# Mixer transforms split into even and odd tokens, worked off block by block between the units of w_in

## The chip, the cores and the metric

The kernel runs on one NeuronCore of one Trainium2 chip. The metric is the device time of one execution in microseconds (us), and the median of several runs is compared. Traces come from single executions under the hardware profiler.

## What is computed

The reference is a two-layer encoder trunk over two sequences of 256 tokens with 1024 features, in fp32, with shared weights. Each layer is half a SwiGLU block, a mixer and another half SwiGLU block, each behind an RMSNorm. The change concerns the mixer of layer 0 alone. Cut to what matters:

```python
p = xn @ w_in                                    # 1024 -> 2048 features: pool part 512, then x0, x1, v of 512 each
a = pool_mixer(p[..., :512], pool_w, pool_scale) # per group of 128: window mean (2, 4, 8, 16 tokens) minus itself, times a 128x128 matrix
hb = short_conv(p[..., 512:], short_w, short_b)  # 3 taps over the tokens
x0, x1, v = split(hb)
k_f = hyena_filter_fft(...)                      # a filter of 512 taps per feature, made by a small network, in frequencies
yh = (irfft(rfft(v * x1, n=512) * k_f)[:256] + (v * x1) * bias) * x0
return concat([a, yh]) @ w_out
```

## The kernel before, in words

Activations lie with features on the 128 partitions and the 512 tokens of both sequences along the free dimension. A matmul of the model is made exact by splitting each operand into a high part in fp32r and the low rest: three matmuls of 512 columns (`three`, lines 1241 to 1246) for each of 8 chunks of 128 input features. Such a group of 24 matmuls, for 128 output features, is a *unit*; one chunk of it is a *step* here. Unit (i, j) of a phase has its weights' high part made by ScalarE (`split_high`, line 470) and the low part by VectorE (`split_low`, line 482), into two buffers that alternate. `ahead` (line 428) says that the split called at unit (i, j) is the one for two units later, and ScalarE's split waits until the unit that used the buffer before is done. `split(i, j)` in the text below is this call, so split(i, 2) makes the weights of unit (i+1, 0).

Phase `w_in` is 4 blocks of 4 units. Block i gives 128 features each of v, x1, x0 and of the pool part. VectorE takes a unit's result out of PSUM times the norm's factor, ScalarE applies the middle tap, VectorE the two outer taps (lines 901 and 904), and the product u = v * x1 goes to `up`. After each block TensorE (PE) turns u with four transposes (`turn_u`, line 1360), and after the first block it makes the filter's time values (line 1521), for which ScalarE's `decays` and VectorE's `filter_in_time` give the decay and the sums. GpSimd adds up the pool windows (lines 1633 to 1644).

Behind the last block come, with no units between: the filter's frequencies (line 1541), 256 odd frequencies of u as cosine and sine sums (1553), the products with the filter's frequencies (VectorE 1224, GpSimd 1649 and 1651), the pool mixing (1560), the transform back (1569), the gate by x0 and the split of the mixer's result into high and low part `ah` and `al` (1228 to 1235). Then phase `w_out`, 8 units, reads `ah` and `al`. These transforms are fp32 matmuls, not split.

The order of each engine's work is written out by hand, engine by engine, and semaphores hold the engines together. Every engine takes its instructions strictly in that order. Weights are loaded by DMA from the SP queue (line 358), the mixer's constants by seven DMAs from ScalarE's queue at the start of w_in (lines 774 to 780).

Of the kernel before, what the change touches and what calls it, by code (L numbers as in the profile page):

```python
# [21 lines left out]
ALU = mybir.AluOpType  # L22
# [26 lines left out]
PROW = SEQ + 2 * PAD  # L49
MAGIC = 1.5 * 2.0 ** 23  # L50
# [142 lines left out]
def build_trunk(nc, a, y_prompt, y_sample):  # L193
# [11 lines left out]
    with ExitStack() as ctx:  # L205
# [44 lines left out]
        def weights(st, buf, n=1):  # L250
# [5 lines left out]
        dft = sb("dft", [P, 2, 2, NFREQ], where=own)  # L256
        idft = sb("idft", [P, 4, SEQ], where=own)
        icnt = sb("icnt", [P, 4, SEQ], where=own)
        kf = sb("kf", [P, 2, 2, HW], where=own)
# [3 lines left out]
        up = sb("up", [P, TOK], where=own)  # L263
        poolw = sb("poolw", [P, 4, P], where=own)
        inner = ExitStack()
        decay, filt = sb("decay", [P, 2, 2, HW], where=inner), sb("filt", [P, 2, 2, HW], where=inner)
        inner.close()
        spec = sb("spec", [P, NSEQ, 2, 2, HW], where=own)
        inner = ExitStack()
        absd, hsum = sb("absd", [P, 2 * HW], where=inner), sb("hsum", [P, 2, HW], where=inner)  # L270
        hdif, ut = sb("hdif", [P, 2, HW], where=inner), sb("ut", [P, TT, HW], where=inner)
        hbias, fwo = sb("hbias", [1, HW], where=inner), sb("fwo", [HID, 2 * HW], where=inner)
        inner.close()
# [37 lines left out]
        kf_mm, kf_done, u_mm, prod_done, spec_done = (sem("kf_mm"), sem("kf_done"), sem("u_mm"), sem("prod_done"),  # L311
                                                      sem("spec_done"))
        mix_mm, inv_mm, gated, ah_done, al_done = (sem("mix_mm"), sem("inv_mm"), sem("gated"), sem("ah_done"),
                                                   sem("al_done"))
# [23 lines left out]
        def unit_source(ph, i, j):  # L338
            if ph.name == "w_in":
                return w_in[bass.ds((3 - j) * KH + i, 1)]  # L340
# [178 lines left out]
        def _(act):  # L519
# [19 lines left out]
            def evacuate(ph, i, j):  # L539
                if ph.name in NEXT_NORM:  # L540
                    residual(ph, i, j, NEXT_NORM[ph.name])
                elif ph.name == "w_in":
                    if j < 3:
                        at = (2 - j) * KH + i
                        dst = x0[:, bass.ds(i, 1), :] if j == 2 else ua[j][:, :]
                        act.wait_ge(evac, ph.group(i, j) + 1 + EVAC_CREDIT)
                        settle(act)
                        act.activation(dst, ga[j % 2][:, :], ACT.Identity, bias=col(V_SB + at),
                                       scale=col(V_SW + 3 * KH + at)).then_inc(conv_done, 1)
                    else:  # L550
                        act.wait_ge(ut_mm, i + 1)
                        settle(act)
                        act.activation(ut[:, :, bass.ds(i * P, P)], bank[7][:, :].rearrange("p (t c) -> p t c", t=TT),
                                       ACT.Copy).then_inc(ut_done, 1)

# [214 lines left out]
            for ph in phases:  # L770
                if ph.name == "w_in":
# [7 lines left out]
                    act.dma_start(idft[:, :, :], a["c_dft"][:, 1].rearrange("p a b m -> p (a b) m")).then_inc(mix_in, 16)  # L779
                    act.dma_start(icnt[:, :, :], a["c_dft"][:, 2].rearrange("p a b m -> p (a b) m")).then_inc(mix_in, 16)  # L780
# [11 lines left out]
                def decays():  # L792
                    act.wait_ge(mix_in, 16 * 7)
                    act.activation(absd[:, :], absd[:, :], ACT.Abs).then_inc(dec_done, 1)
                    act.wait_ge(dec_done, 1)
                    for t in range(2):
                        act.activation(decay[:, t, :, :].rearrange("p a c -> p (a c)"), absd[:, :], ACT.Exp,
                                       scale=cst[:, C_T + t:C_T + t + 1]).then_inc(dec_done, 1)

                phase_loop(act, ph, main_body(ph), after_first=decays if ph.name == "w_in" else None)  # L800
                if ph.name == "w_in":
                    for n in range(4):
                        act.wait_ge(kf_mm, n + 1)
                        act.activation(kf[:, n // 2, n % 2, :], bank[4 + n][:, :], ACT.Copy).then_inc(kf_done, 1)
                    for g in range(4):
                        act.wait_ge(mix_mm, g + 1)
                        act.activation(ah[:, g, :], bank[g][:, :], ACT.Copy,
                                       scale=col(V_PSCALE + g)).then_inc(ah_done, 1)
                    for c in range(KH):
                        act.wait_ge(gated, c + 1)  # L810
                        act.activation(ah[:, 4 + c, :], x0[:, c, :], ACT.Copy).then_inc(ah_done, 1)
# [4 lines left out]
        def _(dve):  # L816
# [68 lines left out]
            def evacuate(ph, i, j):  # L885
                if ph.name == "w_in":
                    if j == 3:
                        scaled(ph, i, j, ppad[:, bass.ds(i, 1), :, PAD:PAD + SEQ].rearrange("p o s t -> p (o s) t"), 3,
                               "p (s t) -> p s t")
                        return  # L890
                    n = 3 * i + j
                    src = ga[j % 2]
                    if not isinstance(n, int) or n > 0:
                        dve.wait_ge(tap_done, 2 * n)
                    scaled(ph, i, j, src[:, :], j)
                    dst = x0[:, bass.ds(i, 1), :] if j == 2 else ua[j][:, :]
                    dst = dst.rearrange("p o (s t) -> p (o s) t", s=NSEQ) if j == 2 else dst.rearrange("p (s t) -> p s t", s=NSEQ)
                    src = src[:, :].rearrange("p (s t) -> p s t", s=NSEQ)
                    at = (2 - j) * KH + i
# [7 lines left out]
                    if j == 1:  # L907
                        dve.wait_ge(tap_done, 2 * n + 2)
                        dve.tensor_tensor(up[:, :], ua[0][:, :], ua[1][:, :], ALU.mult).then_inc(u_done, 1)
                else:  # L910
                    d = out_chunk(ph, i, j)
                    b = unit_bank(ph, i, j)
                    dve.wait_ge(unit_done, ph.unit(i, j) + 1 + UNIT_CREDIT)
                    out = x[:, bass.ds(d, 1), :]
                    dve.scalar_tensor_tensor(out=out, in0=bank[b][:, :], scalar=1.0, in1=x[:, bass.ds(d, 1), :],
                                             op0=ALU.mult, op1=ALU.add).then_inc(evac, 1)
                    residual_low(NEXT_NORM[ph.name], d, j % 2)
# [257 lines left out]
            for ph in phases:  # L1175
# [13 lines left out]
                def filter_in_time():  # L1189

                    for t in range(2):
                        for half in range(2):
                            n = 2 * t + half
                            dve.wait_ge(filt_mm, n + 1)
                            dve.wait_ge(dec_done, 2 + t)
                            dve.scalar_tensor_tensor(out=filt[:, t, half, :], in0=decay[:, t, half, :], scalar=0.05,
                                                     in1=bank[4 + n][:, :], op0=ALU.add, op1=ALU.mult)\
                               .then_inc(filt_done, 1)
                    dve.wait_ge(filt_done, 4)
                    dve.memset(filt[0:1, 0, 1, :], 0.0).then_inc(filt_done, 1)  # L1200
                    dve.wait_ge(filt_done, 5)
                    dve.tensor_tensor(hsum[:, :, :], filt[:, :, 0, :], filt[:, :, 1, :], ALU.add).then_inc(filt_done, 1)
                    dve.tensor_tensor(hdif[:, :, :], filt[:, :, 0, :], filt[:, :, 1, :], ALU.subtract)\
                       .then_inc(filt_done, 1)
                    dve.wait_ge(filt_done, 7)

                    dve.tensor_tensor(hsum[0:1, 0, :], hsum[0:1, 0, :], hbias[:, :], ALU.add).then_inc(filt_done, 1)

                phase_loop(dve, ph, main_body(ph), after_first=filter_in_time if ph.name == "w_in" else None)
                if ph.name == "w_in":  # L1210

                    dve.wait_ge(kf_done, 4)
                    dve.wait_ge(tap_done, 6 * KH)
                    for n in range(4):
                        s, m = n // 2, n % 2
                        part = [ga[0], ua[0]] if n % 2 == 0 else [ga[1], ua[1]]
# [534 lines left out]
```

## Time and profile before

| | us |
|---|---|
| median of 3 runs (lowest to highest) | 1864.13 (1860.33 to 1865.4) |
| the profiled execution, device time | 1859.85 |
| its span, first to last instruction | 1858.1 |
| PE busy in the span | 1848.1 (99%) |
| VectorE, ScalarE, GpSimd busy | 1310.8 (71%), 819.9 (44%), 292.3 (16%) |

The profile shows one execution. Busy time of an engine says how much it had to do, not whether anybody waited for it; the chain of waits, followed back from the last instruction, says what set the end. An fp32 matmul appears as two records, an fp32r matmul as one, and records of PE overlap, so the time from one start to the next is what a matmul costs.

### The profile page before, as it was taken

The numbers are of one execution on the slowest core, as the hardware profiler recorded it, in microseconds if no ns is written. First come the engines' busy times: TensorE is split into PE (matmuls) and PEld (weight loads), VectorE is DVE, ScalarE is ACT, GpSimd is POOL, SyncE is SP. The second block draws the span as 40 slices with busy tenths as digits, with TensorE's granted clock in tenths as the row PEclk, the third lists the DMA queues.
The fourth block names the chain that finished last, engine by engine and source line by source line (L and its number), as shares of the span: only waits on it lengthen the run. The fifth ranks groups of instructions, "written<-read, shape, count | busy, mean of one in ns | idle before, by whom it ended". The sixth has DMA issues, their size and how long they took to land.

```text
span 1858.1 us, 26529 instructions
## 1 busy us (share of the span) xinstructions
PE 1848.1 (99%) x10116; PEld 1581.6 (85%) x10116; DVE 1310.8 (71%) x2086; ACT 819.9 (44%) x1344; POOL 292.3 (16%) x247
## 2 busy tenths in 40 slices
PE   9999999999999999999999999999999999999999
PEld 7898988977688988989889898898777788989889
DVE  7686865975466867768767686686776666868666
ACT  5343443643244433435534343465655543433333
POOL 0210401203301203102021130111111002104011
PEclk9999999999999999999999999999999999999999
DMA  5244236632032222348323223662222232332356
GB/s 186 75 142 119 91 114 173 166 127 91 23 114 102 102 97 86 114 123 229 102 74 131 91 91 114 181 156 86 70 80 79 74 114 74 113 110 90 111 159 162
DMA packets 79737, 210.70 MB, mean 113 GB/s; under 512 B 15144, under 2 KB 28105, under 8 KB 79626
## 3 DMA queue, kind: packets, MB, share of 16 engines
q1 hardware_dynamic: 56800, 182.48, 28.6%
q0 software_dynamic: 9216, 16.78, 5.3%
q10 hardware_dynamic: 13610, 9.93, 1.9%
q8 instruction: 73, 1.20, 0.3%
q14 instruction: 38, 0.31, 0.1%
HBM read 190.29 MB, written 3.93 MB: 105 GB/s over the span
## 4 chain that ended last, share of the span: by engine, by line
PE 98%; DVE 1%; ACT 0%; DMA 0%; issue 0%; SPq 0%; ACTq 0%; DVEq 0%
PE bank L1290 25%; PE bank L1292 25%; PE bank L1291 25%; PE bank L1242 6%; PE bank L1245 5%; PE bank L1246 5%; PE bank L1402 1%; PE bank L1569 1%; PE bank L1553 1%; PE bank L1415 1%; PE bank L1393 1%; PE bank L1423 0%; PE bank L1541 0%; PE bank L1382 0%; DMA x<-in_x_tokens 0%; PE bank L1345 0%
## 5 line engine op out<-in xcount | busy, mean ns | idle before, releaser
L1290 PE MATMUL bank<-xh,whr 128*128 128x512 f32 x1408 | 551.5, 392 | 2.3 <-DVE wlr L466 1.0
L1291 PE MATMUL bank<-xl,whr 128*128 128x512 f32 x1408 | 549.1, 390 | 0.0
L1292 PE MATMUL bank<-xh,wlr 128*128 128x512 f32 x1408 | 549.0, 390 | 0.0
L457 ACT ACTIVATE whr<-rest 128x512 fp32r<-128x512 f32 (+1 forms) x445 | 273.2, 616 | 455.4 <-PE bank L1292 445.5
L466 DVE TENSOR_TENSOR wlr<-rest,whr 128x512 fp32r<-128x512 f32 (+1 forms) x445 | 323.3, 730 | 124.5 <-ACT whr L457 121.7
L1290 PE MATMUL bank<-hsh,whr 128*128 128x256 f32 x1232 | 349.1, 283 | 0.4 <-issue 0.3
L1291 PE MATMUL bank<-hsl,whr 128*128 128x256 f32 x1232 | 348.6, 283 | 0.0
L1292 PE MATMUL bank<-hsh,wlr 128*128 128x256 f32 x1232 | 348.6, 283 | 0.0
L1290 PEld LDWEIGHTS bank<-xh,whr 128*128 128x128 f32 x1408 | 265.1, 188 | 60.0 <-issue 2.1
L1292 PEld LDWEIGHTS bank<-xh,wlr 128*128 128x128 f32 x1408 | 265.0, 188 | 55.7
L1291 PEld LDWEIGHTS bank<-xl,whr 128*128 128x128 f32 x1408 | 265.1, 188 | 55.4 <-issue 1.0
L457 ACT ACTIVATE whr<-raw_area 128x512 fp32r<-128x512 f32 (+1 forms) x243 | 147.6, 608 | 238.7 <-PE bank L1292 233.8
L1290 PEld LDWEIGHTS bank<-hsh,whr 128*128 128x128 f32 x1232 | 236.3, 192 | 1.4 <-DVE wlr L466 0.5
L1291 PEld LDWEIGHTS bank<-hsl,whr 128*128 128x128 f32 x1232 | 236.4, 192 | 0.5
L1292 PEld LDWEIGHTS bank<-hsh,wlr 128*128 128x128 f32 x1232 | 236.4, 192 | 0.0
L466 DVE TENSOR_TENSOR wlr<-raw_area,whr 128x512 fp32r<-128x512 f32 (+1 forms) x243 | 173.1, 715 | 61.8 <-ACT whr L457 60.4
L976 DVE SCALAR_TENSOR_TENSOR x<-bank,x 128x256 f32<-128x256 f32 (+1 forms) x288 | 146.3, 508 | 5.3 <-PE bank L1292 3.7
L928 DVE TENSOR_TENSOR ga<-bank,rbc 128x512 f32<-128x512 f32 x88 | 60.8, 691 | 77.6 <-PE bank L1292 77.5
L1242 PE MATMUL bank<-xh,whr 128*128 128x512 f32 x256 | 103.5, 404 | 0.0
L1588 POOL TENSOR_TENSOR raw_area<-raw_area 128x384 f32<-128x384 f32 (+1 forms) x14 | 17.3, 1235 | 527.1 <-DMA raw_area<-in_ffn_w_down 527.1
L1245 PE MATMUL bank<-xl,whr 128*128 128x512 f32 x256 | 100.0, 391 | 0.0
L1246 PE MATMUL bank<-xh,wlr 128*128 128x512 f32 x256 | 99.8, 390 | 0.0
(188 smaller groups left out, 2114.6 us busy)
## 6 DMA issues: line engine op xcount, KB each, us to landing
rest<-in_ffn_w_up SPq DMA_DIRECT2D x62, 512.0 KB, 4.7
rest<-in_ffn_w_gate SPq DMA_DIRECT2D x61, 512.0 KB, 3.8
rest<-in_ffn_w_down SPq DMA_DIRECT2D x54, 512.0 KB, 4.6
raw_area<-in_ffn_w_gate SPq DMA_DIRECT2D x26, 512.0 KB, 3.7
raw_area<-in_ffn_w_up SPq DMA_DIRECT2D x26, 512.0 KB, 4.7
raw_area<-in_ffn_w_down SPq DMA_DIRECT2D x26, 512.0 KB, 4.6
raw_area<-in_w_qkv SPq DMA_DIRECT2D x24, 512.0 KB, 3.4
rest<-rest POOLq DMA_DIRECT2D x38, 256.0 KB, 4.6
```

Source lines behind the costliest of these rows:

```text
L457: act.activation(whr[:, at:at + st.kb, :].rearrange("p k c -> p (k c)"), weights(st, buf)[:, 0, :], ACT.Copy).then_inc(high, 1)
L466: dve.tensor_tensor(wlr[:, at:at + st.kb, :].rearrange("p k c -> p (k c)"), weights(st, buf)[:, 0, :], whr[:, at:at + st.kb, :].bitcast(F3 ...
L928: dve.tensor_tensor(ga[st.tiles % 2][:, :], bank[st.bank][:, :], rbc[:, :], ALU.mult).then_inc(evac, 1)
L976: dve.scalar_tensor_tensor(out=out, in0=src, scalar=0.5 * sign, in1=out, op0=ALU.mult, op1=ALU.add)\
L1242: pe.matmul(out, wh[w][:, k, :], hi[:, at, :], start=start, stop=False)
L1245: pe.matmul(out, wh[w][:, k, :], lo[:, at, :], start=False, stop=False)
L1246: return pe.matmul(out, wl[w][:, k, :], hi[:, at, :], start=False, stop=stop)
L1290: pe.matmul(out, whr[:, at, :], hi, start=start, stop=False, skip_group_check=onto)
L1291: pe.matmul(out, whr[:, at, :], lo, start=False, stop=False, skip_group_check=onto)
L1292: return pe.matmul(out, wlr[:, at, :], hi, start=False, stop=stop, skip_group_check=onto)
L1393: last = pe.transpose(bank[2 if h % 2 else 6][:, k * SEQ + t * P:k * SEQ + (t + 1) * P], sc[:, h, t, k * P:(k + 1) * P], ident)
L1402: last = pe.matmul(bank[7][a_ * HD:(a_ + 1) * HD, s * SEQ:(s + 1) * SEQ], vs[:, 2 * s + k, a_ * HD:(a_ + 1) * HD], pt[:, h % 2, k, :], sta ...
```

## The change

With tokens split into even and odd ones, the 256 frequencies pair up: frequency m and frequency 255 - m have the same sum over the even tokens and opposite sums over the odd ones (for the sine sums the other way round). So only 128 frequencies are multiplied out, for even and odd tokens apart, and the two halves are their sum and difference. The same is done with the filter and, on the way back, with the even and odd output tokens. The matrices `dft` and `idft` become half as large. The whole mixer work of a block of 128 features then runs between the units of the next blocks, in `w_in_run` of each engine in place of the generic loops; only the last block's way back and pool mixing fall into the first units of w_out, whose chunks are taken in the order 3, 2, 1, 4, 5, 0, 6, 7. Within a block the pool part is now unit 2 and x0 unit 3, and the pooling groups go from window 16 down to window 2. `hooks={k: ...}` runs work on PE ahead of step k of a unit.

```diff
 PE, after
+    unit(ph, 0, 0, waits=[(xl_done, chunk_base(norm) + k + 1) for k in range(KD)])
+    unit(ph, 0, 1, hooks={1: lambda: norm_mean(norm)})
+    unit(ph, 0, 2, hooks={4: filters})
+    unit(ph, 0, 3)
+    for i in range(1, KH):
+        if i == 1:
+            unit(ph, 1, 0, hooks={2: filter_frequencies, 6: lambda: turn_u(0)})
+            unit(ph, 1, 1, hooks={2: lambda: frequencies(0), 5: lambda: pool_mm(0)})
+        else:
+            unit(ph, i, 0, hooks={4: lambda: inverse(i - 2)})
+            unit(ph, i, 1, hooks={5: lambda: pool_mm(i - 1)})
+        unit(ph, i, 2)
+        last = {7: lambda: inverse(KH - 2)} if i == KH - 1 else {}
+        unit(ph, i, 3, hooks={1: lambda: turn_u(i), 4: lambda: frequencies(i), **last})
+    order = [3, 2, 1, 4, 5, 0, 6, 7]
+    unit(ph, 0, 0, waits=parts, ks=order[:5], order=order, hooks={2: lambda: pool_mm(KH - 1)})
+    unit(ph, 0, 1, ks=order[:5], order=order, hooks={1: lambda: inverse(KH - 1)})
+    for j in range(2):
+        unit(ph, 0, j, waits=parts, ks=order[5:], order=order)
...
+def filter_frequencies():
+    pe.wait_ge(filt_done, 8)
+    for n in range(4):
+        q, cs = n // 2, n % 2
+        pe.matmul(bank[4 + n][:, :], dft[:, cs, q, :], (hdif if cs else hsum)[:, q, :], start=True, stop=True).then_inc(kf_mm, 1)
+def turn_u(i):
+    pe.wait_ge(u_done, 2 * (i + 1))
+    pe.wait_ge(*((pool_al, i) if i else (kf_odd, 2)))
...
+def frequencies(i):
+    pe.wait_ge(ut_done, i + 1)
+    pe.wait_ge(*((wide_done, 2 * i) if i else (kf_done, 2)))
+    for q in range(2):
+        for cs in range(2):
+            last = pe.matmul(bank[4 + q][:, cs * SEQ:(cs + 1) * SEQ], dft[:, cs, q, :],
+                             ut[:, q, :, :].rearrange("p s c -> p (s c)"), start=True, stop=True)
+def inverse(c):
+    pe.wait_ge(spec_done, 2 * (c + 1))
...
+            for cs in range(2):
+                last = pe.matmul(bank[6][:, at:at + P], spec[c % 2][:, q, NSEQ * cs + s, :], idft[:, q, cs, :], start=cs == 0, stop=cs == 1)
 VectorE, after
+    split(0, 0); norm_factor(NORM_OF["w_in"]); split(0, 1)
+    take(0, 0); take(0, 1); sums_cleared(NORM_OF["w_in"]); taps(0, 0); taps(0, 1); product(0)
+    filter_in_time()
+    split(0, 2); to_pool(0); split(0, 3); take(0, 3); taps(0, 3); filter_in_frequency()
+    for i in range(1, KH):
+        if i > 1: gate_with(i - 2)
+        split(i, 0); take(i, 0)
+        if i > 1: products(i - 1)
+        taps(i, 0)
+        if i == 1: frequencies(0); products(0)
+        take(i, 1); split(i, 1); taps(i, 1); product(i); product_sums(i - 1)
+        if i > 1: conv_low(i - 2)
+        if i == 1: spectra(0)
+        split(i, 2); to_pool(i)
+        if i > 1: spectra(i - 1)
+        pool_low(i - 1)
+        if i == KH - 1: frequencies(i); products(i)
+        split(i, 3); take(i, 3)
+        if i < KH - 1: taps(i, 3); frequencies(i)
+    i = KH - 1
+    product_sums(i); spectra(i); gate_with(i - 1); taps(i, 3); pool_low(i); conv_low(i - 1); gate_with(i); conv_low(i)
...
+def frequencies(i):           # 2 ops of 512: sum and difference of even and odd terms, from PSUM
+def products(i):              # 2 ops of 1024: with the filter's real and imaginary parts
+def product_sums(i):          # 2 ops of 512
+def spectra(i):               # 2 ops of 512, spec = t1 sum and difference
+def pool_low(i):
+    dve.wait_ge(pool_ah, i + 1)
+    dve.scalar_tensor_tensor(out=al[:, g, :], in0=bank[7][:, :], ...).then_inc(pool_al, 1)
 ScalarE, after
+    block 0: split(0, 0); norm_std; decays(); split(0, 1); conv(0, 0); conv(0, 1); split(0, 2); split(0, 3); conv(0, 3)
+    block 1: filter_odd_terms(); tokens_first(0); split(1, 0); conv(1, 0); odd_terms(0); pool_high(0); split(1, 1); ...
+    later:   conv_high(i - 2); split(i, 0); conv(i, 0); pool_high(i - 1); split(i, 1); conv(i, 1); split(i, 2);
+             tokens_first(i); odd_terms(i); split(i, 3); conv(i, 3)
 GpSimd, after
+    for i in range(KH): g = KH - 1 - i; pool.wait_ge(evac, ph.group(i, 2) + 1 + EVAC_CREDIT); ...
-    for n in range(4): ... pool.tensor_tensor(spec[:, s, 0, m, :], ...); pool.tensor_tensor(spec[:, s, 1, m, :], ...)
```

The engines' orders are written here in one line per stretch; calls and names are those of the diff.

## Rows read from the trace of the kernel before

**Rows 1.** The page, part 4: share of the chain of waits by engine.
```profile
PE 98%; DVE 1%; ACT 0%; DMA 0%; issue 0%; SPq 0%; ACTq 0%; DVEq 0%
```
**Rows 2.** Stretches: length, busy us (instructions) of each engine; last block, transforms.
```profile
437.40:460.10 22.70, 22.70 (x104) 18.53 (x103) 14.16 (x17) 6.70 (x8) 6.16 (x5) 1.00 0.24 73
460.10:497.90 37.80, 37.80 (x122) 22.75 (x121) 19.99 (x28) 8.57 (x13) 17.89 (x14) 1.00 0.07 26
```
**Rows 3.** Chain of waits in order of time: start, us, what (records merged).
```profile
389.09 2.77 PE bank L1521 x6
391.88 1.12 PE bank L1521 x2
...
460.17 6.87 PE bank L1541 x16
467.04 13.73 PE bank L1553 x32
480.77 3.43 PE bank L1560 x8
484.20 13.81 PE bank L1569 x64
...
1264.96 0.89 PE bank L1423 x8
```
**Rows 4.** Timeline of PE behind a turn of u: start, duration, what.
```profile
437.42 0.48 PE L1242 MATMUL bank<-xh,whr 128*128 128x512 f32 x1
437.74 0.40 PE L1245 MATMUL bank<-xl,whr 128*128 128x512 f32 x1
```
**Rows 5.** Timeline of ScalarE and VectorE: splits in block 2 of w_in.
```profile
420.94 1.06 ACT L480 ACTIVATE whr<-raw_area 128x1024 fp32r<-128x1024 f32 x1 [4.37 <-PE bank L1246]
...
426.38 1.06 ACT L480 ACTIVATE whr<-raw_area 128x1024 fp32r<-128x1024 f32 x1 [1.52 <-PE bank L1246]
...
427.48 1.23 DVE L489 TENSOR_TENSOR wlr<-raw_area,whr 128x1024 fp32r<-128x1024 f32 x1 [0.81 <-ACT whr L480]
```
**Rows 6.** Timeline of VectorE: filter in time, first and last; products.
```profile
395.35 2.48 DVE L1196 SCALAR_TENSOR_TENSOR filt<-decay,bank 128x512 f32<-128x512 f32 x4 [1.65 <-ACT decay L797]
...
400.91 0.68 DVE L1207 TENSOR_TENSOR hsum<-hsum,hbias 1x512 f32<-1x512 f32 x1
...
468.89 1.29 DVE L1224 TENSOR_TENSOR spec<-bank,kf 128x512 f32<-128x512 f32 x2 [4.95 <-PE bank L1553]
```
**Rows 7.** Groups by line and form, VectorE: busy us, mean ns, idle before.
```profile
L1228 DVE SCALAR_TENSOR_TENSOR al<-bank,small,ah 128x512 fp32r<-128x512 f32 x4 | 3.0, 751 | 0.6 <-ACT ah L807 0.3
```
**Rows 8.** Timeline of VectorE and GpSimd while pool windows are added, block 3.
```profile
444.84 0.82 DVE L901 SCALAR_TENSOR_TENSOR ua<-ga,small,ua 128x510 f32<-128x510 f32 x1 [0.89 <-ACT ua L548]
...
445.19 1.61 POOL L1644 TENSOR_TENSOR ppad<-win,ppad 128x512 f32<-128x512 f32 x1
...
445.69 1.65 DVE L904 SCALAR_TENSOR_TENSOR ua<-ga,small,ua 128x510 f32<-128x510 f32 x1
```
**Rows 9.** DMA from 377 to 378 us, ScalarE's queue: packets, MB, share.
```profile
q10 hardware_dynamic: 23, 0.05, 11.6%
```
**Rows 10.** Timeline of ScalarE in block 0 and at its end.
```profile
377.87 1.06 ACT L480 ACTIVATE whr<-raw_area 128x1024 fp32r<-128x1024 f32 x1 [3.29 <-PE bank L1246]
...
391.73 1.04 ACT L794 ACTIVATE absd<-absd 128x1024 f32<-128x1024 f32 x1
...
394.09 2.19 ACT L797 ACTIVATE decay<-absd,small 128x1024 f32<-128x1024 f32 x2
```
**Rows 11.** Timeline of PE at the kernel's start and behind its longest idle.
```profile
10.28 0.80 PE L1290 MATMUL bank<-xh,whr 128*128 128x512 f32 x1 [0.56 <-DVE xl L853]
...
14.26 0.40 PE L1290 MATMUL bank<-xh,whr 128*128 128x512 f32 x1
...
1462.26 1.47 PE L1402 MATMUL bank<-pt,vs 128*64 128x256 f32 x8 [1.97 <-ACT pt L707]
...
1464.00 0.40 PE L1245 MATMUL bank<-ol,whr 128*128 128x512 f32 x1
```

More of the change, by code:

```diff
@@ L790, in _ @@
                     continue
[L792 to L800, printed above, removed]
-                if ph.name == "w_in":
[L802 to L811, printed above, removed]
+                if ph.name == "w_in":
+                    w_in_run(ph)
+                else:
+                    phase_loop(act, ph, main_body(ph))
             act.wait_ge(y_out, 32 * KD)
@@ L885, in evacuate, with w_in_run, split, take @@
             def evacuate(ph, i, j):
[L886 to L899, printed above, removed]
+                if ph.name in NEXT_NORM:
+                    d = out_chunk(ph, i, j)
+                    b = unit_bank(ph, i, j)
+                    dve.wait_ge(unit_done, ph.unit(i, j) + 1 + UNIT_CREDIT)
+                    out = x[:, bass.ds(d, 1), :]
+                    dve.scalar_tensor_tensor(out=out, in0=bank[b][:, :], scalar=1.0, in1=x[:, bass.ds(d, 1), :],
+                                             op0=ALU.mult, op1=ALU.add).then_inc(evac, 1)
+                    residual_low(NEXT_NORM[ph.name], d, j % 2)
+            def w_in_run(ph):
+                def split(i, j):
+                    split_low(dve, *ahead(ph, i, j, i == KH - 1))
+                def take(i, j):
+                    n = CONVS * i + CONV_OF[j]
+                    if n >= 2:
+                        dve.wait_ge(tap_done, 2 * (n - 1))
+                    scaled(ph, i, j, ga[n % 2][:, :], j)
+                def taps(i, j):
+                    at, n = CONV_AT[j] + i, CONVS * i + CONV_OF[j]
+                    dst = x0[:, i, :] if j == 3 else ua[j][:, :]
+                    src, dst = (view.rearrange("p (s t) -> p s t", s=NSEQ) for view in (ga[n % 2][:, :], dst))
                     dve.wait_ge(conv_done, n + 1)
@@ L906, in evacuate, with product @@
                                              op0=ALU.mult, op1=ALU.add).then_inc(tap_done, 1)
[L907 to L917, printed above, removed]
+                def product(i):
+                    dve.wait_ge(tap_done, 2 * (CONVS * i + 1) + 2)
+                    if i:
+                        dve.wait_ge(ut_mm, i)
+                    v, x1 = (t[:, :].rearrange("p (s t q) -> p q s t", s=NSEQ, q=2) for t in ua)
+                    for q in range(2):
+                        dve.tensor_tensor(up[:, q, :, :], v[:, q, :, :], x1[:, q, :, :], ALU.mult).then_inc(u_done, 1)
@@ new lines, in to_pool, with filter_in_time @@
+                def to_pool(i):
+                    scaled(ph, i, 2, ppad[:, KH - 1 - i, :, PAD:PAD + SEQ], 2, "p (s t) -> p s t")
+                def filter_in_time():
+                    for t in range(2):
+                        for half in range(2):
+                            n = 2 * t + half
+                            dve.wait_ge(filt_mm, n + 1)
+                            dve.wait_ge(dec_done, 2 + t)
+                            dve.scalar_tensor_tensor(out=filt[:, t, half, :], in0=decay[:, t, half, :], scalar=0.05,
+                                                     in1=bank[4 + n][:, :], op0=ALU.add, op1=ALU.mult)\
+                               .then_inc(filt_done, 1)
+                    dve.wait_ge(filt_done, 4)
+                    dve.memset(filt[0:1, 0, 1, :], 0.0).then_inc(filt_done, 1)
+                    dve.wait_ge(filt_done, 5)
+                    dve.tensor_tensor(hsum[:, :, :], filt[:, :, 0, :], filt[:, :, 1, :], ALU.add).then_inc(filt_done, 1)
+                    dve.tensor_tensor(hdif[:, :, :], filt[:, :, 0, :], filt[:, :, 1, :], ALU.subtract)\
+                       .then_inc(filt_done, 1)
+                    dve.wait_ge(filt_done, 7)
+                    dve.tensor_tensor(hsum[0:1, 0, :], hsum[0:1, 0, :], hbias[:, :], ALU.add).then_inc(filt_done, 1)
@@ new lines, in pool_low @@
+                def pool_low(i):
+                    g = KH - 1 - i
+                    dve.wait_ge(pool_ah, i + 1)
+                    dve.scalar_tensor_tensor(out=al[:, g, :], in0=bank[7][:, :], scalar=col(V_PSCALE + g),
+                                             in1=ah[:, g, :].bitcast(F32), op0=ALU.mult, op1=ALU.subtract)\
+                       .then_inc(pool_al, 1)
+                split(0, 0)
+                norm_factor(NORM_OF["w_in"])
+                split(0, 1)
+                take(0, 0)
@@ new lines, in w_in_run @@
+                take(0, 1)
+                sums_cleared(NORM_OF["w_in"])
+                taps(0, 0)
+                taps(0, 1)
+                product(0)
+                filter_in_time()
+                split(0, 2)
+                to_pool(0)
+                split(0, 3)
+                take(0, 3)
+                taps(0, 3)
+                filter_in_frequency()
+                for i in range(1, KH):
+                    if i > 1:
+                        gate_with(i - 2)
+                    split(i, 0)
+                    take(i, 0)
+                    if i > 1:
+                        products(i - 1)
+                    taps(i, 0)
+                    if i == 1:
+                        frequencies(0)
+                        products(0)
+                    take(i, 1)
+                    split(i, 1)
+                    taps(i, 1)
+                    product(i)
+                    product_sums(i - 1)
+                    if i > 1:
+                        conv_low(i - 2)
+                    if i == 1:
+                        spectra(0)
+                    split(i, 2)
+                    to_pool(i)
+                    if i > 1:
+                        spectra(i - 1)
+                    pool_low(i - 1)
+                    if i == KH - 1:
+                        frequencies(i)
+                        products(i)
+                    split(i, 3)
+                    take(i, 3)
+                    if i < KH - 1:
+                        taps(i, 3)
+                        frequencies(i)
@@ L919, in ffn_run @@
+                i = KH - 1
+                product_sums(i)
+                spectra(i)
+                gate_with(i - 1)
+                taps(i, 3)
+                pool_low(i)
+                conv_low(i - 1)
+                gate_with(i)
+                conv_low(i)
             def ffn_run(ph):
@@ L1187, in _ @@
                     continue
[L1189 to L1207, printed above, removed]
@@ L1260, in bank_read, with unit @@
                 return evac, ph.group(i, j) - look + EVAC_CREDIT
-            def unit(ph, i, j, waits=None, hooks={}, ks=None):
+            def unit(ph, i, j, waits=None, hooks={}, ks=None, order=None):
                 w = split_place(ph, i, j)[0]
@@ L1280, in unit @@
                         pe.wait_ge(*waits[k])
-                    last = three(bank[b][:, :], w, k, b, hi, lo, k, start=k == 0, stop=k == ph.kt - 1,
-                                 between=after if k == ph.kt - 1 else None)
-                if ks[-1] == ph.kt - 1:
+                    last = three(bank[b][:, :], w, k, b, hi, lo, k, start=k == order[0], stop=k == order[-1],
+                                 between=after if k == order[-1] else None)
+                if ks[-1] == order[-1]:
                     last.then_inc(unit_done, 1)
@@ L1496, in _ @@
                     continue
-                def first(ph=ph, name=name):
-                    if name in NORM_OF:
-                        norm = NORM_OF[name]
-                        unit(ph, 0, 0, waits=[(xl_done, chunk_base(norm) + k + 1) for k in range(KD)])
-                        unit(ph, 0, 1, hooks={1: lambda: norm_mean(norm)})
-                        rest = range(2, ph.per)
-                    else:
-                        if name == "w_o":
-                            attention(PAIRS, False, True, False)
-                            rest = range(2, ph.per)
-                        else:
-                            unit(ph, 0, 0, waits=[(al_done, k + 1) for k in range(KD)])
-                            rest = range(1, ph.per)
-                    for j in rest:
-                        unit(ph, 0, j)
-                    if name == "w_in":
-                        turn_u(0)
-                        pe.wait_ge(mix_in, 16 * 7)
-                        for n in range(4):
-                            t, half = n // 2, n % 2
-                            if n == 3:
-                                pe.wait_ge(ut_done, 1)
-                            pe.matmul(bank[4 + n][:, :], h3[:, t * P:(t + 1) * P], fwo[:, half * HW:(half + 1) * HW],
-                                      start=True, stop=True).then_inc(filt_mm, 1)
@@ L1524, in body @@
-                def body(i, last, ph=ph, name=name):
+                if name == "w_in":
+                    w_in_run(ph)
+                    continue
+                if name == "w_o":
+                    attention(PAIRS, False, True, False)
+                for j in range(2, ph.per):
+                    unit(ph, 0, j)
+                with pe.Fori(1, ph.iters) as i:
                     for j in range(ph.per):
                         unit(ph, i, j)
-                    if name == "w_in":
-                        turn_u(i)
```

307 lines of the change are left out of this document (185 added, 122 removed).

## The prediction, made before the changed kernel was run

> **What bounds the kernel now.** The page's chain of waits comes first: 98% of the span is work of TensorE (PE) [rows 1], so another engine's work counts only where PE waits for it. The table by stage comes next: PE is busy for all 22.7 us of the last block of w_in and for all 37.8 us between w_in and w_out, while VectorE (DVE) has 20.0 of the latter and GpSimd 17.9 [rows 2]. So the transforms between the two phases are no chain of waits but plain fp32 matmul time, and the chain in time order says whose: 16 records for the filter's frequencies, 32 for those of u, 8 for the pool mixing, 64 for the way back, and in block 0 the filter's time values [rows 3]. A matmul taken away there is a gain, unless PE meets a wait that it does not have now.
>
> **PE work.** A 512-column fp32 matmul is two records of 0.43 us.
> - Filter values, 4 matmuls: 2.77 + 1.12 = 3.89 now [rows 3], with a short wait in it; 8 records of 0.43 = 3.43 after, inside unit (0,2).
> - Filter frequencies: 6.87 now; 4 matmuls in place of 8, so 3.43.
> - Frequencies of u: 13.73 now. After, per block 4 matmuls of 256 columns. The way back now has that shape: 13.81 / 32 = 0.43 each [rows 3], so 1.73 per block, 6.9 in all.
> - Pool mixing: 3.43, unchanged, but spread over four places.
> - Way back: 13.81 now. After, per block 8 matmuls of 128 columns, each with its own weights. The nearest row is attention's 4 such matmuls in 0.89 [rows 3]: 1.78 per block, 7.1 in all. Bounds: 0.11 each, half that row (a gain of 3.6 more), and 0.43 each as now (6.7 worse); I take the row, which has the same size and type.
> - Four transposes per block stay.
> Removed 17.4. Against it stand 13 new places where PE turns from a unit's matmuls to fp32 and back: the first matmul after such a place takes 0.32 until the next one starts [rows 4] instead of 0.23, a unit's 5.44 us over its 24 matmuls [rows 5], so some 0.1 each, 1.2 in all. PE work: -16.2 us.
>
> **What moves along.** The seven constant loads of ScalarE's queue stay where they are, two of them half as large (0.5 MB less). SP issues the same weight loads behind the same waits. GpSimd loses its 8 sums and takes the pooling groups in the opposite order. DVE loses 16 products and gets, per block, frequencies (2 ops of 512), products (2 of 1024), sums and spectra (4 of 512), all between the units. Prices: an op of 512 takes 0.69, or 0.6 until the next [rows 6], a scalar_tensor_tensor 0.75 [rows 7]; one of 1024 1.23, or 1.15 [rows 5]. That is 6 x 0.6 + 2 x 1.15 = 5.9 per block, and the gate, its low part and the pool's low part (2.0), which stood behind w_in: some 8 us on top of 14.2 [rows 2], in a block of PE work of 22 + 5 us. It fits; the order in which DVE gets to it is what matters. No row shows a DVE op that reads every second element (product, gate): between the usual price and twice it; I take the usual one, and the double costs 0.8 where DVE is late.
>
> **New waits.** A unit takes 5.44 us and ScalarE's split starts when the unit two before is done [rows 5]; one of a unit's 8 steps is 0.68.
>
> *Turns of u.* The turn in unit (i,3) comes after one step, and for i >= 1 waits for `pool_low(i-1)`, which frees its bank. On DVE that instruction stands behind split(i,2) and to_pool(i), and these wait for the end of unit (i,2); everything of PE is queued behind the turn. Counted from that end, for i = 2 and 3: ScalarE's split 1.1, DVE's split 1.15, to_pool 0.65, first spectrum op 0.65, second 0.65, pool_low 0.75, wake-up 0.05: 5.0. To it comes GpSimd: its first window op starts when to_pool is done, just as DVE runs two ops on SBUF tiles. The rows show what then happens: a GpSimd op waited for a DVE op, ran 1.14 us, and the next DVE op, 0.75 by itself, took 1.65 [rows 8]; so the second spectrum op waits one GpSimd op, 1.1. Sum 6.1, less the step of 0.68 that PE had: a wait of 5.4 us, twice. The Trainium skill, SBUF — State Buffer, section Who interferes with whom, has it that a DVE instruction with two SBUF inputs shares a port with a GpSimd instruction that reads SBUF and that one blocks the other whole; without that rule each wait would be 4.3. Bounds: 4.2 to 6.5.
>
> For i = 1 spectra(0) stand ahead of split(1,2), and with products(0) they make DVE late: from the end of unit (1,1) it has 0.7 left of products(0), then take 0.6, split 1.15, taps 1.5, product 0.8, sums 1.2, spectra 1.3 = 7.25, against 5.44 + 1.1 when the split could start. So 0.7 + 1.1 + 1.15 + 0.65 + 0.75 + 0.05 - 0.68 = 3.7 us; bounds 2.9 and 5.
>
> *Weights of unit (1,0).* DVE makes their low part after the whole filter_in_time. The chain starts with the constants: their last bytes came in the microsecond from 377 [rows 9]; with 0.5 MB less I take 376.0. Behind them stand, now ahead of split(0,1) on ScalarE, the decays: 391.73 to 396.28, 4.55 us [rows 10]. Then split 1.1, and on DVE split 1.15, two takes 1.25, memset 0.5, taps 3.05, product 0.8, filter_in_time 6.2 (395.35 to 401.6 [rows 6]), split 1.15: 395.8. PE had unit (0,1) done at 377.8 [rows 10], then has (0,2) and (0,3) and the filter values, 2 x 5.44 + 3.5: 392.2. A wait of 3.6 us; bounds 0 (constants 2 us earlier, and each DVE op a little shorter) and 6.
>
> *Into w_out.* Until inverse(3) PE has 7 steps and a pool matmul, 5.8 us; DVE needs split 1.1 + 1.15, take 0.6, sums 1.2, spectra 1.35 = 5.4. The last low part comes 5.5 us later, PE asks for it after 1.8 + 5 x 0.68 = 5.2. Unit (0,2)'s weights can be split only 3 steps, 2.0 us, before PE wants them and need 2.3. Together 0.5; bounds 0 and 3.
>
> **Sum.** -16.2 + 3.6 + 3.7 + 5.4 + 5.4 + 0.5 = +2.4 us. The profiled execution took 1859.85 (span 1858.1, 1.75 around it), so 1862.2 by it; the median of the runs is 4.3 higher, so 1866 for a median. The gain of the matmuls is given back as waits of PE.
>
> **Rivals.**
> 1. *The waits are at their floor and the small matmuls cheap.* For it: DVE is busy 14.2 of 22.7 [rows 2], and if it is never late and GpSimd does not collide, the waits are 0 + 2.9 + 4.2 + 4.2 + 0 = 11.3; with way-back matmuls at 0.11 the work falls by 19.8. Against it: the turn's wait is tied to a unit's end and can't be shorter. -8.5 us, 1856.
> 2. *The clock falls in the waits.* At the start of the kernel 9 matmuls from 10.28 to 14.26 came 0.44 apart, after half a microsecond of idle PE; from then on they come at 0.23 [rows 5, 11]: TensorE's 1.2 and its 2.4 GHz. One such stretch costs 9 x 0.21 = 1.9. The longest idle time that this trace has at the upper level, 2.0 us, leaves the matmuls behind it at 0.40 [rows 11], so for waits of 3.6 to 5.4 the trace doesn't decide. Falls after two to four of the waits: +2.4 + 3.8 to 7.6, so 1870 to 1874, slower from the second fall on. The Trainium skill, TensorE: Matmul & The Clock Gate, section HAM oscillation, has such falls in idle gaps between bursts of matmuls; by that rule this rival is what happens in at least the two long waits.
> 3. *DVE becomes late in every block.* Its order is strict, and in blocks 2 and 3 it reaches split(i,2) by my count at 6.4 us after unit (i,1), with 0.15 to spare. A delay before it goes whole into the turn's wait: two ops at double price for their stride (0.8), two collisions with GpSimd (0.9 each [rows 8]), some 2.6 in three blocks: +7.8, 1874. Against it: GpSimd's windows end before most of this work.
>
> **Numbers.** Forecast 0.49, first rival 0.17, second 0.20, third 0.14. What this measurement can tell from no change is about 0.3%, 5.6 us. The forecast's own range, 1860 to 1871, lies nearly all within that; the first rival is faster, the other two mostly slower: faster 0.18, same 0.47, slower 0.35. The range of 1856 to 1876 takes in the bounds of the waits and most of the rivals.
>
> **What would show it.** In the profile after: the first transpose of blocks 1 to 3 with an idle time of 3 to 6 us, released by DVE's write of `al`; the first matmul of unit (1,0) idle some 3 us, released by `wlr`; PE's share of the chain lower by about 1%, with DVE and ScalarE in its place; the stretch from the start of w_in to the end of w_out as long as before, within a few us; the way-back records near 0.11 each; matmuls 0.23 apart right behind each wait (the clock stays) or 0.43 (rival 2). A turn that doesn't wait, or a unit (1,0) that starts on time, would make the forecast wrong on the fast side; late splits in other units, on the slow side.

## The result, and the profile after

The changed kernel took 1875.27 us (median of 5 runs, 1873.63 to 1880.12) against 1864.13 for the kernel before: a ratio of 1.0078, with a 95% interval of 1.0064 to 1.0091. It is slower by 0.8%, where no change was forecast; the time lies just inside the stated range. The profiled execution took 1875.11 (span 1873.3).

The first view is the table by stretch, once for each kernel, cut at the same two instructions: from the first matmul of `w_in` to the matmul that takes the mean for the norm in the unit behind w_out. Columns are length, then busy us (instructions) of PE, weight loads, VectorE, ScalarE, GpSimd, then granted TensorE clock, DMA share and GB/s. Before:

```profile
365.70:547.52 181.82, 181.80 (x750) 139.33 (x750) 110.95 (x139) 63.50 (x81) 35.40 (x27) 1.00 0.27 91
```

After:

```profile
366.66:561.22 194.56, 173.79 (x743) 138.13 (x743) 126.17 (x161) 65.03 (x83) 25.98 (x19) 0.95 0.24 83
```

This stage holds 12.7 of the 15.2 us by which the spans differ. The rest lies in stages that the change doesn't touch: 1.0 ahead of it and 1.5 behind it, where the clock fell once in layer 1's attention (last section). PE was busy for the whole stage before. After, it is busy 8.0 us less and idle 20.8 us, and its granted clock is 0.95. Two things are thus to be explained: the idle time, and why matmul work that should fall by 16.2 fell by 8.0 only.

The waits of PE in the changed kernel (what waited, on what; us in all, times, longest) give the idle time: three turns of u, two late weights, one way-back matmul.

```profile
PE bank L1548 <- DVE al L1062: 14.3, 3, 5.2
PE bank L1404 <- DVE wlr L498: 5.8, 2, 5.4
PE bank L1569 <- DVE x L1052: 0.6, 1, 0.6
```

The share of the chain by engine, where PE had 98% [rows 1], shows the same:

```profile
PE 90%; DVE 5%; DMA 2%; issue 1%; ACT 1%; SPq 0%; ACTq 0%; DVEq 0%; POOLq 0%
```

The chain in order of time (start, us, what) shows where it leaves PE. The first part runs to the first matmul of unit (1,0), the second to the turn of block 2 and what stands behind it.

```profile
370.75 8.39 DMA icnt<-in_c_count
379.17 1.06 ACT absd L588
...
381.54 2.19 ACT decay L591 x2
383.73 0.95 ACT whr L489
384.77 1.23 DVE wlr L498
...
391.46 2.49 DVE filt L993 x4
...
397.62 1.22 DVE wlr L498
398.88 0.80 PE bank L1404
...
408.15 0.44 PE bank L1548 x4
...
457.06 1.23 DVE wlr L498
458.29 0.60 DVE ppad L940
458.88 2.09 DVE spec L1045 x2
460.98 0.68 DVE al L1062
461.79 1.09 PE bank L1548 x4
462.87 0.43 PE bank L1404
...
466.29 0.43 PE bank L1408
466.71 1.86 PE bank L1557 x8
468.57 0.23 PE bank L1404
...
504.95 1.78 PE bank L1569 x16
```

Until 398.88 PE waits for a chain that began with the load of the last of the constants, issued 28 us earlier: decays, split of unit (0,3), filter in time, then the low part of unit (1,0)'s weights. The turn of block 2 waits for split, `ppad`, two spectra and the pool's low part, in VectorE's written order.

Behind that wait PE is slow: four transposes take 1.09, where block 0's turn (408.15), which waited for nothing, took 0.44, and nine matmuls follow at 0.43 until 466.71, then 0.23 again. The granted clock from 461.79 to 466.71 is 0.50, TensorE's 1.2 GHz in place of 2.4. PE's timeline (start, us, what, idle before) shows slow matmuls behind each of the four waits. Behind that of block 1 they do not come at once: the turn (428.06) and the matmuls up to 428.98 still run at the upper clock (1.00 from 428.06 to 429.20), and the slow ones follow some 1.3 us behind the wait's end.

```profile
398.88 0.80 PE L1404 MATMUL bank<-xh,whr 128*128 128x512 f32 x1 [5.39 <-DVE wlr L498]
...
428.06 0.63 PE L1548 MATMUL bank<-small,up 128*128 128x128 f32 x4 [3.85 <-DVE al L1062]
...
428.98 0.39 PE L1408 MATMUL bank<-xh,wlr 128*128 128x512 f32 x1
...
429.54 0.63 PE L1407 MATMUL bank<-xl,whr 128*128 128x512 f32 x1
...
461.79 1.09 PE L1548 MATMUL bank<-small,up 128*128 128x128 f32 x4 [5.24 <-DVE al L1062]
...
496.25 1.09 PE L1548 MATMUL bank<-small,up 128*128 128x128 f32 x4 [5.24 <-DVE al L1062]
```

### The profile page after: what moved, and what is told of

Its sections match the earlier page's. It is cut to its first block, busy times and chain, and to the rows that moved or that the text cites. A ratio compares the mean times of both kernels' runs of the same rounds, so it can differ in the third digit from the quotient of the medians.

```text
span 1873.3 us, 26434 instructions
## 1 busy us (share of the span) xinstructions
PE 1839.7 (98%) x10108; PEld 1579.2 (84%) x10108; DVE 1326.1 (71%) x2108; ACT 821.3 (44%) x1346; POOL 283.6 (15%) x239
## 4 chain that ended last, share of the span: by engine, by line
PE 90%; DVE 5%; DMA 2%; issue 1%; ACT 1%; SPq 0%; ACTq 0%; DVEq 0%; POOLq 0%
PE bank L1453 24%; PE bank L1454 24%; PE bank L1455 24%; PE bank L1404 5%; PE bank L1407 4%; PE bank L1408 4%; DMA rest<-rest 1%; PE bank L1636 1%; PE bank L1627 1%; PE bank L1649 1%; DVE wlr L498 1%; ACT whr L489 1%; DMA icnt<-in_c_count 0%; DVE ga L940 0%; PE bank L1657 0%
```

## The experiments

The theory behind all of them: the 12.7 us by which the stage got longer are PE's idle time in four places and a slow clock behind each of them, less the matmul gain. The rivals are that the matmul gain is smaller than computed, or that the waits are not made by VectorE's order but lie deeper. Of six runs, four came with one series of the kernel before (median 1862.8 of 14 runs), two with another (1863.55 of 11). Ratios are to the kernel before; intervals are 95%.

**The pool's low part earlier.** In blocks 1 to 3, VectorE frees the bank for the turn one unit earlier.

```diff
                     split(i, 1)
+                    pool_low(i - 1)
                     taps(i, 1)
...
-                    pool_low(i - 1)
                     if i == KH - 1:
```

> Alone against the changed kernel: VectorE's pool_low(i-1) stands right behind split(i,1) instead of behind to_pool(i). Theory (the loss is PE idle in the turns' waits, 14.3 us, plus slow matmuls behind those waits, some 6.8 us): the turns of blocks 1 to 3 wait for nothing, matmuls behind them come 0.23 apart, and the time falls by 17 to 22 us, from 1875 to 1853 to 1858. Rival (VectorE has too much to do between the units): the waits turn up elsewhere, as late splits or late spectra, and the time falls by less than 10 us, to 1865 or more. The wait of 5.4 us before unit (1,0) stays in both.

Measured: 1854.4 us (1853.15 to 1857.51), ratio 0.9953 (0.9941 to 0.9966). The same stage, and then PE's waits in it:

```profile
368.32:542.34 174.02, 167.85 (x743) 133.65 (x743) 126.94 (x161) 64.90 (x83) 28.32 (x19) 0.98 0.28 92
```

```profile
PE bank L1404 <- DVE wlr L498: 5.1, 2, 4.7
PE bank L1569 <- DVE x L1052: 0.7, 1, 0.7
PE bank L1548 <- DVE up L981: 0.4, 1, 0.4
```

Two of the turns' three long waits are gone and one has 0.4 left; one wait of 4.7, that for unit (1,0)'s weights, stays. The stage is 20.5 us shorter than after the change: 14.6 of idle time (0.7 of it at the wait that stays, 5.39 there and 4.67 here) and 5.9 of busy time with the same 743 matmuls. One instruction's place turned the change from a loss into a gain.

**PE kept busy in the waits.** The waits stay; 5 fp32 matmuls whose result nobody reads run ahead of unit (1,0), and 4 ahead of each turn of blocks 1 to 3. `filled_turn(i)` is `filler(4, 4)` and then `turn_u(i)`; the waits that keep the banks of the fillers free are left out here.

```diff
+                def filler(b, count):
+                    for _ in range(count):
+                        pe.matmul(bank[b][:, :], mean_of[:, :], sqacc[:, :], start=True, stop=True)
...
+                        filler(0, 5)
                         unit(ph, 1, 0, hooks={2: filter_frequencies, 6: lambda: turn_u(0)})
...
-                    unit(ph, i, 3, hooks={1: lambda: turn_u(i), 4: lambda: frequencies(i), **last})
+                    unit(ph, i, 3, hooks={1: lambda: filled_turn(i), 4: lambda: frequencies(i), **last})
```

> The changed kernel with idle PE filled: 5 fp32 matmuls of 512 columns (0.43 us per record, two records each, 4.3 us) ahead of unit (1,0) and 4 (3.4 us) ahead of each turn of blocks 1 to 3, into PSUM banks that are free, results unused. No wait gets shorter. Theory (the clock falls because PE idles, and that costs 8 us on top of the waits): matmuls behind all four places come 0.23 apart, the mean granted clock is 1.000, and the time falls by 6 to 9 us, to 1866 to 1869. Rival (the slow matmuls come from the mixture of fp32 and fp32r work, not from idling, or the filling makes the waits longer): slow matmuls stay, the time stays at 1875 or rises.

Measured: 1868.71 us (1865.79 to 1869.7), ratio 1.0027 (1.0017 to 1.0036). The stage, and the stretch around block 2's turn:

```profile
367.03:553.24 186.21, 180.74 (x777) 138.77 (x777) 126.17 (x161) 65.06 (x83) 26.04 (x19) 1.00 0.25 86
...
428.00:462.00 34.00, 32.19 (x145) 25.13 (x144) 20.93 (x27) 9.08 (x11) 8.94 (x7) 1.00 0.18 63
```

The same stretch of the changed kernel without fillers:

```profile
428.00:462.00 34.00, 28.71 (x127) 23.44 (x128) 20.92 (x27) 9.07 (x11) 8.00 (x7) 0.92 0.22 75
```

The clock is 1.00 in place of 0.95, and the stage 8.4 us shorter although PE has 17 more matmuls. These are 34 records of 0.43, 14.6 us; without them it is busy 166.1, and the changed kernel's 173.8 thus hold some 7.6 us of slow clock. A short wait remained and left the clock up:

```profile
458.34 0.63 PE L1548 MATMUL bank<-small,up 128*128 128x128 f32 x4 [1.81 <-DVE al L1062]
```

This is the run that separates the wait from the clock: VectorE's order is untouched, and the time still falls. It also speaks against the rival that mixing fp32 with fp32r matmuls makes them slow, as the mixture stayed.

**The weights of unit (1,0) earlier.** VectorE splits them ahead of the filter in time, ScalarE makes the decays after the two middle taps, and the filter's work on PE moves to later steps.

```diff
-                filter_in_time()
                 split(0, 2)
+                filter_in_time()
...
-                        decays()
...
                     conv(i, 1)
+                    if i == 0:
+                        decays()
...
-                        unit(ph, 1, 0, hooks={2: filter_frequencies, 6: lambda: turn_u(0)})
-                        unit(ph, 1, 1, hooks={2: lambda: frequencies(0), 5: lambda: pool_mm(0)})
+                        unit(ph, 1, 0, hooks={5: filter_frequencies, 7: lambda: turn_u(0)})
+                        unit(ph, 1, 1, hooks={3: lambda: frequencies(0), 6: lambda: pool_mm(0)})
```

> Alone against the changed kernel: VectorE makes the weights of unit (1,0) ahead of filter_in_time, ScalarE the decays behind the first two convolutions, and the filter's frequencies, the first turn and the first frequencies of u come some steps later. The turns' waits stay. Theory: the wait of 5.4 us before unit (1,0) and the slow matmuls behind it (1.5 us) go, 1875 falls to 1867 to 1870. Rival (the filter's chain from the constants on is too long for block 1 wherever the weights stand): the wait moves to the filter's frequencies or the first turn, and less than 3 us are gained.

Measured: 1870.01 us (1867.48 to 1873.2), ratio 1.0038 (1.0026 to 1.0051), the upper end of what was expected. The stage, and the waits for `al`:

```profile
365.28:553.95 188.67, 172.68 (x743) 137.42 (x743) 126.34 (x161) 64.94 (x83) 26.84 (x19) 0.95 0.25 85
```

```profile
PE bank L1549 <- DVE al L1063: 14.9, 3, 5.2
```

The first wait is gone; the turns' waits are as before or a little longer (4.46 in block 1 instead of 3.85). The stage is 5.9 us shorter: 4.8 of idle time and 1.1 of busy time.

**Both moves.** The edits of the first and third experiment together.

> Both edits, pool_low early and the weights of unit (1,0) early. Theory: all four waits and all slow matmuls go, 20.7 + 8.3 = 29 us less than the changed kernel, 1844 to 1849; that is the 16 us of fp32 matmul work below the kernel before, about 1.008 to 1.011 times as fast as it. Rival (VectorE's load between the units is the limit): some waits remain and it stays above 1855, level with the kernel before or a little faster.

Measured: 1849.53 us (1844.83 to 1852.98), ratio 0.9921 (0.9907 to 0.9934): faster than both kernels, though half a microsecond above the expected range. The stage and PE's waits:

```profile
368.13:535.93 167.80, 166.17 (x742) 132.26 (x742) 127.41 (x161) 64.76 (x83) 29.22 (x19) 1.00 0.28 96
```

```profile
PE bank L1570 <- DVE x L1053: 0.7, 1, 0.7
PE bank L1405 <- DVE wlr L498: 0.4, 1, 0.4
PE bank L1549 <- DVE up L982: 0.4, 1, 0.4
```

Against the changed kernel the single moves took 20.5 and 5.9 us off the stage, both together 26.8, so they add up. Here the matmul gain stands by itself: PE is busy 166.17 at full clock, 15.6 less than the 181.80 before. That rules out the rival that the matmuls gained too little, and since both moves only reorder, the other one too.

**GpSimd kept off VectorE.** In blocks 2 and 3 the pool windows wait until the spectra of the block before are written.

```diff
                 pool.wait_ge(evac, ph.group(i, 2) + 1 + EVAC_CREDIT)
+                if i >= 2:
+                    pool.wait_ge(spec_done, 2 * i)
```

> The changed kernel, but GpSimd starts the pool windows of blocks 2 and 3 only when VectorE's two spectra ops ahead of pool_low are done. Theory (the second spectra op waits for a GpSimd op that reads SBUF): the pair of spectra ops in blocks 2 and 3 takes 1.29 us as in block 1 instead of 2.17, the turns' waits of blocks 2 and 3 fall from 5.24 to 4.4 us, the time by 1.7 us, to 1873 or 1874. Rival (the pair is slow for another reason, its operands or the PSUM reads around it): 2.17 and 5.24 stay.

Measured: 1875.82 us (1874.39 to 1876.43), ratio 1.0066 (1.0051 to 1.008). The timelines of VectorE and GpSimd around the two spectra of block 2, first in the changed kernel, where GpSimd's first window starts between them, then VectorE's here:

```profile
458.80 2.17 DVE L1045 TENSOR_TENSOR spec<-t 128x512 f32<-128x512 f32 x2
...
459.03 1.40 POOL L1803 TENSOR_TENSOR win<-ppad 128x542 f32<-128x542 f32 x1 [25.53 <-DVE ppad L940]
```

```profile
459.06 1.28 DVE L1045 TENSOR_TENSOR spec<-t 128x512 f32<-128x512 f32 x2
```

The pair takes 0.89 less, and both long waits are that much shorter, as PE's timeline of this run shows for block 2 (second line):

```profile
427.56 1.09 PE L1548 MATMUL bank<-small,up 128*128 128x128 f32 x4 [3.85 <-DVE al L1062]
...
461.15 1.09 PE L1548 MATMUL bank<-small,up 128*128 128x128 f32 x4 [4.35 <-DVE al L1062]
```

```profile
366.77:560.57 193.80, 175.60 (x743) 139.34 (x742) 124.41 (x161) 65.07 (x83) 24.70 (x19) 0.94 0.25 83
```

But the time did not come down. By the stage, PE is idle 18.2 instead of 20.8 us (0.8 of that at the first wait, which the edit doesn't touch) and busy 1.8 longer with the same matmuls. Part of that lies where the edit does nothing: in block 1, behind the same wait of 3.85, the stretch from the turn to the first matmul behind the frequencies took 6.43 here and 5.67 in the changed kernel. So the cost of a fall differs by 0.8 at one and the same place, nearly half of what this edit was to bring. In blocks 2 and 3 that stretch took 6.70 and 6.84 instead of 6.43 and 6.27, so 0.3 and 0.6 of the 0.9 gained at each wait went into slow matmuls. The collision with GpSimd is shown, its worth in time isn't.

**The pool's low part ahead of the spectra.** In blocks 2 and 3, a smaller move than the first one.

```diff
                     if i > 1:
+                        pool_low(i - 1)
                         spectra(i - 1)
-                    pool_low(i - 1)
+                    else:
+                        pool_low(0)
```

> The changed kernel, but in blocks 2 and 3 pool_low stands ahead of the two spectra ops, still behind to_pool. By the chain of the turn's wait (spectra 2.1 us less) the waits of blocks 2 and 3 fall from 5.24 to 3.1 us, 4.2 us in all; the wait of block 1, 3.85, stays. What is open is the clock: if a wait of 3.1 us still sends it down, the time falls by 4 us, to 1871; if the clock holds there, the turns and steps behind are at full pace too, another 5 us, to 1866.

Measured: 1868.59 us (1867.99 to 1873.8), ratio 1.0037 (1.0025 to 1.005), between the two answers. The stage, and PE behind block 2's turn:

```profile
366.70:554.56 187.86, 171.98 (x742) 136.77 (x742) 127.43 (x161) 65.03 (x83) 26.02 (x19) 0.96 0.25 86
```

```profile
458.92 0.93 PE L1550 MATMUL bank<-small,up 128*128 128x128 f32 x4 [3.14 <-DVE al L1062]
...
462.59 0.40 PE L1409 MATMUL bank<-xl,whr 128*128 128x512 f32 x1
```

A wait of 3.14 still brings the clock down, so the theory that a wait somewhat shorter would leave it up falls. The slow stretch ends sooner, though: 3.7 us behind the turn's start, against 4.9 in the changed kernel (461.79 to 466.71). PE is idle 4.9 us less, of which 0.7 again is at the first wait.

**The stages side by side.** Idle is length less busy; slow is busy time above the 166.2 of the run with both moves (for the fillers, less their 14.6).

| kernel | stage | idle | slow | waits of over 3 us |
|---|---|---|---|---|
| after | 194.6 | 20.8 | 7.6 | 4 |
| pool's low part earlier | 174.0 | 6.2 | 1.7 | 1 |
| PE kept busy | 186.2 | 5.5 | 0 | 0 |
| weights earlier | 188.7 | 16.0 | 6.5 | 3 |
| both moves | 167.8 | 1.6 | 0 | 0 |
| GpSimd later | 193.8 | 18.2 | 9.4 | 4 |
| low part ahead of spectra | 187.9 | 15.9 | 5.8 | 4 |

Every run with a wait of over 3 us in this stage has slow matmuls, on average 1.5 to 2.4 us for each such wait; the two runs without one have a granted clock of 1.00 over the stage.

## Why the prediction was wrong

The forecast was -16.2 of PE work and +18.6 of waits. Measured: -15.6, +20.8, and +7.6 that the sum did not have: +12.8.

- **The step that failed: the clock in the waits.** The sum took every matmul behind a wait at full speed, and left the fall to the second rival with 0.20, because the longest idle time in the trace of before was 2.0 us [rows 11]. The rival is what happened, and at all four waits. Its price, 1.9 us for each fall, was right on average (7.6 / 4), which is partly luck: taken against the run with fillers (4.07 us from the turn to the first matmul behind the frequencies, 5.67, 6.43 and 6.27 in the changed kernel), the three turns cost 1.6, 2.4 and 2.2. The upper end of the rival's times, 1874, is 1.3 us from the median. The Trainium skill, TensorE: Matmul & The Clock Gate, section HAM oscillation, has such falls in idle gaps between bursts; this trace agrees in all four (granted clock 0.92 over the 34 us around block 2's turn, 1.00 with the gap filled). The choice was the mistake: a trace that doesn't reach such waits was read as if it spoke for the upper level, and the forecast should have taken the price of the fall into its sum. Even the wait of 2.0 us that the trace did have says little: the same one brought the clock down in the profile of the changed kernel (last section), so it was luck that it left the clock up in the trace of before.
- **The term that was mis-sized: the first wait.** 3.6 forecast, 5.39 in the profile (4.6 to 4.7 in three of the experiments). Taking off the 1.0 us by which the stage starts later, PE came to unit (1,0) at 392.5 against 392.2 forecast; the weights were ready at 397.9 against 395.8. All of that is the start of the chain: the last constants landed at 379.17, 378.2 on the old clock, and not at 376.0. That half-sized loads would be there a microsecond earlier was an assumption without a row. Some 0.7 us of it belongs to this one execution: in the four experiments that leave this part as it is, the landing came 7.6 to 7.7 us behind the issue instead of 8.4, at 377.4 to 377.5 on the old clock, still in the same microsecond as before [rows 9]. The time from there to the weights, 19.7 us, was forecast as 19.8.
- **The turns' waits held.** 3.7, 5.4 and 5.4 forecast; 3.85, 5.24 and 5.24 in the profile, with the releaser that was named. GpSimd's part of the long ones, 1.1 in the sum, measured 0.89; the row itself gave 0.9 (1.65 less 0.75) [rows 8]. The Trainium skill, SBUF — State Buffer, section Who interferes with whom, lets the two engines shut each other out; 2.17 against 1.28 us for the pair of spectra agrees. That this term is worth its length in time did not show.
- **The matmul work held.** 15.6 against 16.2. The way back takes 1.78 per block, the row's value to the hundredth; the frequencies 1.73 where the clock is up.
- **Into w_out** 0.5 was forecast for two small waits; they took 0.43 and 0.6.
- **The other rivals.** VectorE was not late in every block: the waits for its splits stayed at the first and one of 0.43. The first rival's floor of 11.3 us of waits was far off; but what was held against it, that a turn's wait can't be shorter because it hangs on a unit's end, was wrong. It hangs on where `pool_low` stands, and one line further up removes it, which the working named but did not follow up.
- **What was to be seen.** The chain's PE share fell to 90% and not by 1%: the chain follows VectorE for all the time between two waits, not only for the waits themselves.

## What to carry to other kernels

When work is moved off the bound engine or spread between its units, price each new wait twice: its length, and the clock that the matmuls behind it lose; here waits of 3 to 5 us cost on average 1.5 to 2.4 us more each, and a wait of 2 us cost 1.6 more in some profiles and nothing in others. Before giving a change up, look at what the waiting instruction waits for: a bank freed by an instruction that stands late in a strict order is mended by moving that one instruction, and here two moves turned +0.8% into -0.8%. Matmuls that nobody reads keep the clock up, but they are second best: they bought 8.4 of the stage's 26.8 us.

## What the runs showed of the hardware

- Idle times from 3.14 to 5.39 us were all followed by matmuls at 0.43; those of 1.80 and 1.81 ahead of the turns with fillers were not. Between these it differs from one execution to the next. The wait of 2.0 us in layer 1's attention [rows 11] is in all eight profiles. In five the clock stayed up, in three (the changed kernel, the pool's low part earlier, both moves) it fell right behind it. In the changed kernel, with 0.50 granted from 1477.20 to 1480.60:

```profile
1476.17 1.78 PE L1636 MATMUL bank<-pt,vs 128*64 128x256 f32 x8 [1.96 <-ACT pt L780]
...
1478.47 0.63 PE L1407 MATMUL bank<-ol,whr 128*128 128x512 f32 x1
```

From there to the next such group took 5.44 us in each of these three profiles and 3.86 in the other five, so a fall behind 2 us of idle PE cost 1.6. A wait of 2.39 brought the clock down too (at 1238.02 in the run with fillers). Near the kernel's start waits of 2.02 to 2.70 left it up in five profiles, and in another it was down behind one of 1.49.

- The cost of a fall is not fixed: behind the same wait of 3.85 block 1's transposes took 0.63 in one profile, where the clock fell only behind them, and 1.09 in another. So a wait made shorter by 0.9, but still long, brought nothing that the time shows.
- The last of seven constant loads landed 8.39 us after its issue in the changed kernel, and 7.6 to 7.7 in four experiments, although two of the loads had been halved. From 375.00 to 379.10 the DMA engines were 97% busy with these loads and SP's weight loads together, so they may have been the limit; that isn't shown, as no run changed these loads.
